# Expert biases held in one buffer, ten weight places, an earlier router and a final norm from PSUM, in a hybrid attention and MoE block

**Trace summary.** How to read it: one execution, slowest core, us unless ns; L and a number is a source line. 1 busy time by engine, 2 the same in 40 slices (tenths; PEclk the granted TensorE clock), 3 DMA queues, 4 the chain that set the end, 5 groups by cost and what they waited for, 6 DMA issues and landing times.

```text
span 1284.0 us, 13114 instructions
## 1 busy us (share of the span) xinstructions
PE 1222.1 (95%) x5170; PEld 510.8 (40%) x5170; DVE 244.8 (19%) x628; ACT 216.6 (17%) x376; POOL 4.4 (0%) x13
## 2 busy tenths in 40 slices
PE   8999999999999999999999999999999999999996
PEld 5664565544533333333333333333333333333332
DVE  1336343211231112111121111111111111111112
ACT  3130231200311111111111111111111111111101
POOL 0000000000000000000000000000000000000000
PEclk9999999999889999999999999999999999999999
DMA  9733333444779999999999999999999999999993
GB/s 366 313 124 139 123 112 117 152 169 177 281 302 417 430 430 430 430 430 427 432 427 432 427 432 429 430 430 429 431 428 430 430 432 427 432 429 431 430 428 163
DMA packets 41851, 453.42 MB, mean 353 GB/s; under 512 B 5952, under 2 KB 6592, under 8 KB 9312
## 3 DMA queue, kind: packets, MB, share of 16 engines
q1 hardware_dynamic: 38992, 449.37, 83.4%
q10 hardware_dynamic: 2768, 3.54, 0.8%
q0 software_dynamic: 64, 0.13, 0.0%
HBM read 451.97 MB, written 1.05 MB: 353 GB/s over the span
## 4 chain that ended last, share of the span: by engine, by line
PE 65%; DMA 28%; SPq 4%; DVE 1%; issue 1%; ACT 0%; ACTq 0%; DVEq 0%
PE bank L1011 21%; PE bank L752 13%; PE bank L1040 12%; DMA rot_a<-in_b_gate_up 11%; DMA att<-in_b_gate_up 8%; DMA roped<-in_b_gate_up 7%; PE bank L740 7%; PE bank L973 2%; SPq L459 2%; PE bank L945 2%; PE bank L964 2%; DMA mem_qr<-in_kv_lora_g 2%; SPq L454 1%; PE bank L734 1%; PE bank L956 1%; PE bank L1030 1%
## 5 line engine op out<-in xcount | busy, mean ns | idle before, releaser
L1011 PE MATMUL bank<-ring,att 128*64 128x512 f32 x1376 | 302.6, 592 | 0.0
L1011 PEld LDWEIGHTS bank<-ring,att 128*64 128x64 f32 x1376 | 98.7, 137 | 196.6 <-issue 194.1
L1040 PE MATMUL bank<-ring,roped 128*64 128x512 f32 x688 | 154.7, 597 | 0.8 <-ACT roped L700 0.7
L1402 DVE TENSOR_SCALAR att<-bank 128x512 f32<-128x512 f32 x32 | 22.1, 692 | 661.3 <-PE bank L1011 661.3
L752 PE MATMUL bank<-ring,hT_m 128*128 128x512 f32 (+1 forms) x320 | 129.1, 556 | 0.0
L696 ACT ACTIVATE roped<-att 128x512 f32<-128x512 f32 x32 | 20.2, 630 | 404.6 <-DVE att L1402 404.6
L1040 PEld LDWEIGHTS bank<-ring,roped 128*64 128x64 f32 x688 | 47.7, 138 | 90.9 <-issue 86.6
L752 PEld LDWEIGHTS bank<-ring,hT_m 128*128 128x128 f32 x320 | 59.3, 190 | 55.7 <-issue 52.1
L1011 PE MATMUL bank<-mem_kv,att 128*64 128x512 f32 x336 | 75.7, 592 | 0.0
L964 PE MATMUL bank<-rot_b,mem_qr 64*128 64x512 f32 x264 | 65.6, 615 | 0.7 <-ACT rot_b L704 0.7
L945 PE MATMUL bank<-mem_v,mem_qr 128*64 128x512 f32 x256 | 62.2, 607 | 0.1
(11 more groups left out here) (194 smaller groups left out, 967.6 us busy)
## 6 DMA issues: line engine op xcount, KB each, us to landing
ring<-in_w_gate_up SPq DMA_DIRECT2D x86, 2048.0 KB, 32.3
ring<-in_w_down SPq DMA_DIRECT2D x43, 2048.0 KB, 36.6
mem_kv<-in_w_gate_up SPq DMA_DIRECT2D x21, 2048.0 KB, 35.0
ring<-in_w_in SPq DMA_DIRECT2D x10, 2048.0 KB, 7.3
mem_q<-in_w_down SPq DMA_DIRECT2D x11, 1024.0 KB, 31.8
mem_qn<-in_w_down SPq DMA_DIRECT2D x11, 1024.0 KB, 34.7
hT_m<-in_w_gate_up SPq DMA_DIRECT2D x11, 1024.0 KB, 29.2
mem_k<-in_w_gate_up SPq DMA_DIRECT2D x11, 1024.0 KB, 32.5
```

Of the source, the lines that this page charges most:

```text
L1011: ins = nc.tensor.matmul((BG, BL)[n // 2][SLOTS * (n % 2):SLOTS * (n % 2 + 1), :], lhs, w[k][:, n * COLS:(n + 1) * COLS], start=False, sto ...
L1040: ins = nc.tensor.matmul(BY[SLOTS * n:SLOTS * (n + 1), :], ACT_T[:, k, SLOTS * h:SLOTS * (h + 1)], w[k // 2][:, a:a + COLS], start=(h == 0 ...
L1402: nc.vector.tensor_scalar(GC, BG[:, :], SWIGLU_LIMIT, None, ALU.min).then_inc(clipped, 1)
```

**Starting point.**

| what | value |
|---|---|
| median of three | 1280.78 us |
| profiled execution, its own time | 1285.77 us |
| its span in the profile | 1284.0 us |
| TensorE matmul (PE) busy | 1222.1 us, 95% |
| VectorE (DVE) busy | 244.8 us, 19% |
| ScalarE (ACT) busy | 216.6 us, 17% |
| DMA | 453.42 MB, mean 353 GB/s |
| mean granted TensorE clock | 0.982 |

**Reference program.**

```python
# x: (1, 256, 1024) float32; 32 experts, top 4, D_EXPERT 1024
def rms_norm(x, g):
    return x * lax.rsqrt(jnp.mean(x * x, axis=-1, keepdims=True) + 1e-6) * g

def moe_ffn(xn, w_router, b_router, w_gate_up, b_gate_up, w_down, b_down):
    logits = xt @ w_router + b_router
    top_vals, top_idx = lax.top_k(logits, 4)
    gates = softmax(top_vals)
    ...                              # tokens sorted by expert
    def expert_block(args):          # the tokens of one expert e
        h = xb @ w_gate_up[e] + b_gate_up[e]
        gate = jnp.minimum(h[:, :1024], 7.0)
        lin = jnp.clip(h[:, 1024:], -7.0, 7.0)
        glu = gate * jax.nn.sigmoid(1.702 * gate)
        return ((lin + 1.0) * glu) @ w_down[e] + b_down[e]
    ...                              # times the gates, added per token

def reference(...):
    h = rms_norm(x, norm_attn_g)
    proj = h @ w_in                  # latents, q/k/v, indexer, gates
    y_a = mla_attention(...) @ w_o_mla
    y_b = dsa_attention(...) @ w_o_dsa
    merged = g[:, :, 0, :] * y_a + g[:, :, 1, :] * y_b
    x = x + merged @ w_out
    hn = rms_norm(x, norm_ffn_g)
    x = x + moe_ffn(hn, ...)
    return rms_norm(x, norm_final_g)
```

**Change tried.**

- **Biases.** All experts' gate-up biases are laid out as 128 rows of 512 and loaded once by one DMA from GpSimd's queue. For each expert VectorE makes a one-hot stationary (`pick`) from two constant tables, and the bias matmul picks the expert's rows with it.
- **Places.** There are ten places of 2 MB, each filled by one DMA: the ring slots, `early` (attention's buffers, free after the last head), `mem_kv`, `queries`, and `late` (the transposed activations). The first is `early`, the last `late`.
- **Router.** The norm's gain is multiplied into the router's weights in advance, so the unscaled residual is transposed; the logits of tile 0 are computed inside the last output projection; squares are summed by halves, each tile has its own root, and the root's table is loaded ahead. Tile 0's count is added to both ranks in two matmuls in place of three.
- **Accumulators.** The residual is put in the four PSUM banks by an identity matmul before the first expert; the scatters add to it.
- **End.** The final norm reads the banks, works by halves on ScalarE and VectorE and stores four pieces. The branches for experts with over 64 tokens stand around it. TensorE's first three experts are no longer written out ahead of its loop.

```diff
-    LOADS, PLACES, PERIOD = 6, 9, 3
+    LOADS, PLACES, PERIOD = 6, 10, 5
-    ORDER = freed[0:3] + [SPARE_A, SPARE_B] + freed[3:] + [SPARE_C]
+    ORDER = [EARLY] + freed[0:4] + [GATES, QUERIES] + freed[4:] + [LATE]
...
-        place = [(r[:, 0:RINGW // 2], r[:, RINGW // 2:RINGW]) for r in ring]
-        place += [(mem_kv[:, 0:2048], mem_kv[:, 2048:4096]), (mem_q[:, :], mem_qn[:, :]), (hT_m[:, :], mem_k[:, :])]
+        place = [r[:, :] for r in ring] + [early[:, 0:RINGW], mem_kv[:, :], queries[:, :], late[:, :]]
...
-            def bias_load(r, e):
-                for g in range(2):
-                    sp.dma_start(BIAS[r][SLOTS * g:SLOTS * g + 2, :],
-                                 bgu_v[e, g, :, :].rearrange("e n c -> (e n) c")).then_inc(bias_in[r], 16)
...
+                elif ORDER[n] == EARLY:
+                    wait_sb(sp, f"o{NH - 1}")
+                elif ORDER[n] == LATE:
                     wait_full(sp, "logits")
                     sp.wait_ge(hf_ready, 2 * T)
+                    sp.wait_ge(squares, 5 * T)
+                    sp.wait_ge(seeded, 2 * T)
...
+            USED = load_used[0:GU_LOADS - 1] + [h_done, load_used[GU_LOADS], y_ps]
+
             def item(i, r, e, first=0):
-                if isinstance(i, int) and i < PERIOD:
-                    sp.wait_ge(zeroed, i + 3)
-                else:
-                    sp.wait_ge(bias_used, i - 2)
-                bias_load(r, e)
                 for j in range(first, LOADS):
...
+                    back, before = divmod(j - PLACES, LOADS)
+                    sp.wait_ge(USED[before], i + (back + 1))
                     item_load(r, j, e)
...
+            pool.dma_start(BIAS, b_gate_up).then_inc(bias_in, 16)
...
+            nc.scalar.activation(root[:, N_OUT:N_OUT + 1], const("ones")[:, 0:1], ACT.Sqrt)
...
+                    if (t, c) == (1, 1):
+                        one("xo", "wo1", 1, 1, HT, ks=range(0, 4))
+                        wait_sb(pe, "xo01")
+                        turned("nT", X, 1, [0])
+                        turned_in("nT", 0)
+                        pe.wait_ge(router_scaled, 1)
+                        logits(0, range(0, 8), claim("logits"))
+                        one("xo", "wo1", 1, 1, HT, ks=range(4, 8))
...
+            def residual(t, h):
+                b = 2 * t + h
+                pe.wait_ge(psum_emptied[b], USES[b])
+                nc.tensor.matmul(bank[b][:, :], ident, X[:, t, h * COLS:(h + 1) * COLS], start=True, stop=False)\
+                    .then_inc(seeded, 1)
...
-            for t in range(T):
-                ot = o[:, t * N_EXPERTS:(t + 1) * N_EXPERTS]
-                for b in range(t + 1):
-                    last = nc.tensor.matmul(ot, const("ones") if b < t else const("before"), CH3[:, b, :],
-                                            start=(b == 0), stop=(b == t))
-            last.then_inc(full("rank"), 1)
+            nc.tensor.matmul(o[:, 0:TE], const("before"), CH, start=True, stop=False)
+            nc.tensor.matmul(o[:, N_EXPERTS:TE], const("ones"), CH3[:, 0, :], start=False, stop=True)\
+                .then_inc(full("rank"), 1)
...
-            def bias(m, r):
-                pe.wait_ge(bias_in[r], m * 32 + 32)
+            def bias(i):
+                pe.wait_ge(pick_ready, i + 1)
                 for g, b in enumerate((BG, BL)):
                     half = slice(SLOTS * g, SLOTS * (g + 1))
-                    ins = nc.tensor.matmul(b[:, :], const("half_of")[half, :], BIAS[r][half, :], start=True, stop=False)
+                    ins = nc.tensor.matmul(b[:, :], PICK[half, :], BIAS[half, :], start=True, stop=False)
...
+            def pick(i, e):
+                if not (isinstance(i, int) and i == 0):
+                    dve.wait_ge(bias_used, i)
+                one_expert = cst[:, bass.ds(e + CONST["expert_of"][0], 1)]
+                nc.vector.tensor_scalar(PICK, const("row_of"), one_expert, None, ALU.mult).then_inc(pick_ready, 1)
...
+            def last_norm():
+                n_squares[0] = 5 * T
+                for b in range(2 * T):
+                    square_of_bank(b)
+                for t in range(T):
+                    roots_of(5 + t, N_OUT + t, N_OUT + t + 1)
+                for t in range(T):
+                    act.wait_ge(rstd_ready, 5 + t)
+                    act.wait_ge(out_gained, t + 1)
+                    nc.scalar.activation(X[:, t, 0:COLS], X[:, t, 0:COLS], ACT.Identity,
+                                         scale=rstd[:, N_OUT + t:N_OUT + t + 1]).then_inc(out_ready[2 * t], 1)
...
+                times_gain(0)
+                mean_of(0, SQ_OUT, N_OUT)
+                times_gain(2)
+                mean_of(1, SQ_OUT, N_OUT)
+                inverse_root(0, 5, N_OUT)
+                inverse_root(1, 5, N_OUT)
+                times_both(1)
+                times_both(3)
```

More of the change, by code:

```diff
@@ L143, in hybrid_block_kernel @@
     tiles += [f"{n}{c}{t}" for n in ("ya", "yb") for c in range(2) for t in range(T)][:-1]
[L144 to L145 removed]
+    tiles += ["mT00", "yb11", "mT01", "xo00", "mT10", "mT11", "xo10", "xo01", "nT00", "nT01", "xo11", "nT10"]
+    tiles += ["logits", "nT11", "rank", "count"]
     NBANK = 8
[L148 removed]
+    ROUTING = {"nT10": 4, "xo11": 6, "logits": 7, "nT11": 5, "rank": 5, "count": 6}
     TILE, USES = {}, [0] * NBANK
@@ L230, in hybrid_block_kernel @@
         q_rot = [att[:, COLS * (2 + t):COLS * (3 + t)] for t in range(T)]
[L231 to L239, removed]
+        w_rt = mem_lt[:, D_MODEL:D_MODEL + KD * N_EXPERTS].rearrange("p (k n) -> p k n", k=KD)
+        XG = mem_lt[:, 0:512]
+        XGT = mem_lt[:, 512:1024].rearrange("p (k s) -> p k s", k=4)
+        GC = early[:, 4096:4608]
+        AC = cst[:, CONST["cos_d"][0]:CONST["cos_d"][0] + COLS]
+        junk = roped[:, 512:1024]
         SG = roped[:, 0:512]
@@ L300, in hybrid_block_kernel @@
         b_down_in = sem("b_down_in")
-        bias_in = [sem(f"bias_in{r}") for r in range(3)]
+        bias_in = sem("bias_in")
+        pick_ready = sem("pick_ready")
         squares = sem("squares")
@@ L350, in hybrid_block_kernel @@
         extra_step = sem("extra_step")
-        out_ready = sem("out_ready")
+        out_ready = [sem(f"out_ready{n}") for n in range(2 * T)]
         stored = sem("stored")
@@ L384, in over_extra, with over_extra_by_period @@
                         item(q)
-        def over_extra_by_period(eng, prepare, item, n_extra):
+                finish()
+        def over_extra_by_period(eng, prepare, item, n_extra, finish=lambda: None):
             m0, r0 = divmod(N_EXPERTS, PERIOD)
@@ L507, in _ @@
             over_extra_by_period(sp, lambda: None, extra, load_n_extra(sp))
-            for t in range(T):
-                sp.wait_ge(out_ready, t + 1)
-                sp.dma_start(out_v[:, t, :], X[:, t, :]).then_inc(stored, 16)
-            sp.wait_ge(stored, 16 * T)
+            for n in range(2 * T):
+                t, cols = n // 2, slice(n % 2 * COLS, (n % 2 + 1) * COLS)
+                sp.wait_ge(out_ready[n], 1)
+                sp.dma_start(out_v[:, t, cols], X[:, t, cols]).then_inc(stored, 16)
+            sp.wait_ge(stored, 16 * 2 * T)
         @block.gpsimd
@@ L652, in _ @@
                     nc.scalar.activation(g, g, ACT.Sigmoid).then_inc(gate_sig, 1)
-            act.dma_start(gain_out, norm_final_g.partition_broadcast(P)).then_inc(out_gain_in, 16)
+            act.dma_start(gain_ffn, row(norm_ffn_g)).then_inc(gain_in, 16)
+            for c in range(2):
+                act.dma_start(gain_out[c], norm_final_g[c * COLS:(c + 1) * COLS].partition_broadcast(P))\
+                    .then_inc(out_gain_in, 16)
             for t in range(T):
@@ L657, in _, with square_of, scaled_rows, turned_out @@
                     evacuate(f"mT{t}{q}", HT[:, 4 * q:4 * q + 4, tok(t)], blocks(f"mT{t}{q}"))
[L659 to L667, removed]
+            nc.scalar.activation(root[:, N_OUT:N_OUT + 1], const("ones")[:, 0:1], ACT.Sqrt)
+            def square_of(t, c):
+                wait_sb(act, f"xo{c}{t}")
+                n = SQ_FFN + 2 * t + c
+                square(ssq[:, n:n + 1], X[:, t, c * COLS:(c + 1) * COLS], junk, D_MODEL ** -0.5)
+            def scaled_rows(t):
+                act.wait_ge(rstd_ready, 3 + t)
+                act.wait_ge(hf_ready, 2 * t + 2)
                 nc.scalar.activation(HN[:, t, :], HN[:, t, :], ACT.Identity,
                                      scale=rstd[:, N_FFN + t:N_FFN + t + 1]).then_inc(hn_ready, 1)
+            def turned_out(t, q):
+                evacuate(f"nT{t}{q}", HT[:, 4 * q:4 * q + 4, tok(t)], blocks(f"nT{t}{q}"))
+            square_of(0, 0)
+            square_of(0, 1)
+            turned_out(0, 0)
+            turned_out(0, 1)
+            roots_of(3, N_FFN, N_FFN + 1)
+            scaled_rows(0)
+            square_of(1, 0)
+            turned_out(1, 0)
+            square_of(1, 1)
+            turned_out(1, 1)
+            roots_of(4, N_FFN + 1, N_FFN + 2)
+            scaled_rows(1)
```

(120 more changed lines are left out.)

155 lines of the change are left out of this document (84 added, 71 removed).

**Forecast.** Weight transfers were taken to bound the expert loop; savings of 4.9 us (tenth place), 3.5 (router), 4 (resident biases) and 1 (final norm) summed to 13.4 us, giving 1267 us, range 1261 to 1273.

**Outcome.** The edit saved 0.52% of the run time.

The changed kernel takes 1276.11 us (median of five, 1273.22 to 1276.5) beside 1282.28 us for the kernel before in the same set (1280.61 to 1283.97). The ratio is 0.9948 with a 95% interval of 0.9935 to 0.9962: faster by 0.52%, some 6.7 us, where 13.4 us were forecast, and above the forecast range of 1261 to 1273.

A forecast was written before the change was run, and what follows sets the result against it.

The forecast's parts named there:

- The sign: Whole kernel: faster by over 0.2% was given 0.94, within 0.2% 0.02, slower 0.04.
- What bounds the kernel: Expert loop: transfers set the pace; the end is the loads' restart, plus loads left, plus what follows the last one.
- The tenth place: Attention's output projections: one place filled early in idle DMA time leaves 182 loads instead of 183, minus 4.9 us.
- The earlier router: Router: the reordering brings logits and first expert about 3.5 us forward, and the loads with them, minus 3.5 us.
- The price of a load: Expert loop: a 2 MB load takes 4.9 us at 429 GB/s, an expert of six about 29.3 us.
- A loss of rate: Expert loop, rival: TensorE hands places back later, loads lose 2%, costing 18 us, about 1285 us; given little chance.
- The queued bias rows: End of kernel: TensorE waits for the last expert's queued bias row; with resident biases it follows the data, minus 4 us.
- The final norm: After the last down-projection: reading PSUM directly and working in halves should save 1 us of 11.
- The one-hot on VectorE: Expert loop: the added work fits in VectorE's 20 us of idle time per expert and costs nothing.

**Why the prediction was wrong: a 128-byte shift took back 5 us.**

The change brought 11.8 of the forecast 13.4 us where its side effect was taken out, and 6.7 us with it; the side effect was not looked for. The constants table grew by 32 columns, 128 bytes per partition, for the new one-hot tables. The buffers behind it, with four of the ten places for weights, then began 128 bytes past a multiple of 512 bytes instead of on one, and their transfers got slower. With 96 unused columns behind the constants, and nothing else, the changed kernel took 1268.93 us in place of 1276.11, inside the forecast range of 1261 to 1273; its ratio to the kernel before went from 0.9948 to 0.9908, which is 5.1 us (each ratio is known to 0.0014 either way, so this is good to about 2.5 us). With the constants 32 columns wider, and nothing else, the kernel before went from 1282.24 to 1288.48 us. That is the main cause of the measured size. The sign came from three gains (a tenth place for weights, an earlier first expert, no bias rows queued among the weights) of 13 to 14 us in all.

Point by point:

- **What bounds the kernel: right.** The forecast said that the end is the restart of the loads, plus the loads left, plus what follows. Delaying the first expert by 8.0 us lengthened the span by 7.8 us, though TensorE had time to spare in every expert.
- **The tenth place, forecast 4.9 us: right.** Without it the changed kernel took 1279.30 us against 1273.98, 3.8 us by the ratios, and the last weights landed 5.2 us later.
- **The earlier router, forecast 3.5 us: right in size, and only in part for the reason given.** The first expert matmul moved from 361.04 to 356.84 us and the loads with it, 4.2 us. The forecast counted the reordering alone. But TensorE's granted clock was at its lower level for 13.7 us of this stretch in the kernel before and at the upper one throughout in the changed kernel, and the eight gather matmuls of 512 columns took 3.68 and 1.94 us: 1.7 us of the 4.2. Why the clock stayed up was not tested. In the kernel before with its buffers shifted, where the lower level lasted 10.2 us, the way from the indexer's first top-8 (92 us) to the first expert was 1.3 us shorter; against that kernel 2.9 us are left as the gain.
- **The price of a load, taken as unchanged at 4.9 us: this is the step that failed.** It was read from a kernel in which three of nine places lay on multiples of 512 bytes, and carried over to a layout with none. From the restart to the last landing a load cost 4.921 us in the changed kernel and 4.899 with the addresses restored; over 182 loads that is 4.0 us. The rate of the loop shows it too: 430 GB/s before, 428 changed, 430 with the addresses restored. A loss of rate had been named as the way to 1285 us, at 2% and from TensorE handing places back late; what came was under 0.5%, and the addresses alone brought it back. In the kernel before, whose two halved places suffer more, the shift cost 0.036 us per load, 6.6 us over 183.
- **The queued bias rows, forecast 4 us through TensorE's lag: right in size, wrong in mechanism.** Put back into the changed kernel, they made it 1280.30 us against 1273.98, 5.0 us by the ratios. In that profile 3.3 us were a later last landing and only 0.8 us was TensorE standing further behind the last weights. The forecast also took the last down-projection to follow the last landing by 3.6 us. It did not: it began only after the fourth gate-up load (1246.5 us), that load's 3.7 us of matmuls and 4.4 us of swiglu, took 7.1 us and ended 5.5 us behind the last landing (before: 7.3), 1.8 us gained where 4 were counted. The forecast's 34 us of work behind the bias row's landing were 36.3 us (1236.5 to 1272.8), on which nothing in the sum depends.
- **The final norm, forecast 1 us: not gained.** From the last down-projection to the end of the span the traces show 11.2 us before and 11.2 after. The arithmetic got shorter by 1.1 us (from the first matmul of the last scatter to the last VectorE result 7.5 us before, 6.4 after); what follows, with four stores in place of two, got longer by as much (from that result to the end 3.0 us, then 4.1). That the number of stores is the reason was not tested.
- **The one-hot on VectorE, forecast free: nothing speaks against it.** VectorE is busy 121 of 840 us in the loop, and the chain that ended last passes through its swiglu steps and not through the one-hot. No run took it out alone.
- **Why the two traces hid the miss.** They differ by 11.0 us: the last landing came 9.2 us earlier (8.4 forecast), TensorE's lag behind it was 1.8 us shorter (4 forecast) and what follows was as long as before (1 forecast). They show the same 4.922 us per load, since two changes of the loads cancel: without the bias rows a load gets cheaper by 0.02 us, with the shift dearer by the same. Only undoing the parts showed it: with nine places, five extra matmuls ahead of the first expert, the bias rows queued again and two places filled by halves, the changed kernel took 1291.32 us against 1281.81 for the kernel before. With the same four undone and the addresses restored it took 1284.66 us against 1282.24; these last 2.7 us (by the ratio) are not explained. The gap between 11.0 us and the 6.7 us of the timed runs is, to 0.5 us, the profiled execution of before, at 1285.77 us against a median of 1282.28, and that of the changed kernel, at 1274.75 against 1276.11, which lie 3.5 us above and 1.4 us below.

The sum also started at 1280.78 us, the median of three runs; from 1282.28, the median of five, it would have come to 1268.9 us and missed by 7.2 us instead of 9.1.

**What to carry to other kernels.**

When transfers into SBUF set the pace, the address at which each destination begins belongs to the kernel's tuning: print the addresses before and after an edit that resizes any buffer ahead of them, and pad. When the measured gain is smaller than the terms of the sum, put the parts back one by one and then all together: if all together overshoots the old kernel, something not on the list has changed. Small transfers queued among large ones can cost more than their bytes: here the last weights landed 3.3 us later, where the small packets would come to 0.6 us per engine if all 16 shared them, and a load counts when its last engine is done. Look at the granted clock before a gain is put down to a new order of the work.

**What the runs showed of the hardware that was not expected.**

- **Start addresses.** Packets of 8 KB into SBUF took 309.0 ns at multiples of 512 bytes and 313.7 ns at 128 bytes past one, 16 KB packets 611 ns at their fastest and 614.7 on average with all places shifted; with four of ten places at multiples of 512 a load into one of them took 4.84 us and one into the others 4.90. The Trainium skill, DMA: Bandwidth & Descriptors, section "How a descriptor splits into AXI transactions", says that reads go in pieces of 256 bytes from aligned addresses, and that a descriptor that starts off one costs extra beats of 32 bytes. By its rule, told there for reads, a start 128 bytes off adds four beats, an estimate of 1.6% for 8 KB and 0.8% for 16 KB; the traces show 1.5% and 0.6%, here with the shift on the side that is written. Only offsets of 0 and 128 bytes were run, so whether 256 suffices was not tried.
- **Halves can cost.** With shifted addresses, two 1 MB transfers in place of one of 2 MB, in two of ten places, cost 2.1 us by the ratios and 2.9 us by the landings: the 8 KB packets took 313.7 ns, and a piece of 16 KB in two of them 627 ns, where one 16 KB packet took 614.7.
- **Uneven engines.** With two 4 KB transfers per expert between the weights, the 16 engines' landings of one load drifted from 1.7 to 5.6 us apart over the loop, two engines standing 2.6 us behind the rest at the end; without them they stayed 2.3 to 2.6 us apart.
- **The clock.** In the kernel before the granted clock shows 0.98 in the loop, with eight stretches of 3.4 us at the lower level (1.2 of 2.4 GHz), each just after TensorE had waited 2.1 to 2.4 us for a bias row (some waits as long were not followed by one); in the changed kernel, whose waits for weights last at most 1.3 us, it shows 1.00. In the loop the transfers set the pace in both, so this gave no time there. In the router it did: the kernel before stood at the lower level from 346.5 to 360.2 us, the changed kernel not at all, and eight matmuls of 512 columns took 3.68 and 1.94 us.
